# Retention's last steps: where VectorE splits the first pieces of the gated output's operand

### What does this kernel compute?

```python
def step(state, inp):                      # retention, one chunk, each of 4 heads
    qi, ki, vi = inp
    scores = jnp.einsum('bhnd,bhmd->bhnm', qi, ki) * intra_decay
    o = jnp.einsum('bhnm,bhme->bhne', scores, vi) + \
        jnp.einsum('bhnd,bhde->bhne', qi * q_decay, state)
    state = chunk_decay * state + jnp.einsum('bhmd,bhme->bhde', ki * k_decay, vi)
    return state, o
...
o_ret = from_chunks(head_layernorm(o_ret)) * jax.nn.silu(r_g)
y_gla = o_gla @ w_gla_out                  # the next stage's first product
y_ret = o_ret @ w_ret_out
```

### Which lines change?

In the last step (e = 31) VectorE now does `weights(31)` first and then splits pieces 0 and 1; pieces 2 to 5 are split behind that step's norm and gate, and pieces 6 and 7 behind the norm of the last outputs. Before, pieces 0 to 3 were split at the end of step 30 and pieces 4 to 7 at the end of step 31. The order on the other engines and of the loads is the same.

```diff
             for e in range(RS):
                 weights(e)
+                if e == RS - 1:
+                    mixed_lo(dve, 0)
+                    mixed_lo(dve, 1)
                 if e >= 2 and e <= RS - HEADS:
                     gate(e - 2)
                 if e:
                     outputs(e - 1)
                 if e > RS - HEADS:
                     gate(e - 2)
 ...
-                if e >= MIXED_STEP:
-                    for i in range(4 * (e - MIXED_STEP), 4 * (e - MIXED_STEP) + 4):
-                        mixed_lo(dve, i)
+            for i in range(2, 6):
+                mixed_lo(dve, i)
             outputs(RS - 1)
+            for i in range(6, 8):
+                mixed_lo(dve, i)
             gate(RS - 2)
             for i in range(8, 12):
                 mixed_lo(dve, i)
```

### What did one profiled run look like?

The page is one execution under the profiler, slowest core; times in us unless marked ns, Lnnn a source line. Parts: engine busy times, 40 slices in busy tenths (PEclk is TensorE's granted clock), DMA queues, the critical chain, the costliest instruction groups (busy, mean ns, idle before and its releaser), DMA issues. The chain is left out here.

```text
span 2298.7 us, 26902 instructions
## 1 busy us (share of the span) xinstructions
PE 2255.8 (98%) x10174; PEld 1825.6 (79%) x10174; DVE 1207.0 (53%) x1257; ACT 614.9 (27%) x969; POOL 1636.5 (71%) x992
## 2 busy tenths in 40 slices
PE   8999999999999999999998999999999999999998
PEld 7888888888888888876665888878778888878887
DVE  7322222245018887844445434333877777785473
ACT  4323333222112222211112211114444444431211
POOL 5787777745446655577674468862999999989894
PEclk9999999999999999999999999999999999999999
DMA  4233333334422333265556556643122222245444
GB/s 177 101 110 110 110 110 110 110 117 156 163 104 97 106 105 115 92 199 173 164 161 209 192 203 214 223 167 124 59 74 83 83 84 89 88 144 210 146 142 151
DMA packets 174708, 308.95 MB, mean 134 GB/s; under 512 B 12224, under 2 KB 90304, under 8 KB 174592
## 3 DMA queue, kind: packets, MB, share of 16 engines
q1 hardware_dynamic: 174160, 306.27, 39.7%
q10 hardware_dynamic: 432, 1.11, 0.1%
HBM read 217.16 MB, written 90.18 MB: 134 GB/s over the span
## 5 line engine op out<-in xcount | busy, mean ns | idle before, releaser
L407 PE MATMUL psum<-act_hi,w_hi 128*128 128x512 f32 x1272 | 505.1, 397 | 3.2 <-POOL w_lo L2800 1.2
L409 PE MATMUL psum<-act_hi,w_lo 128*128 128x512 f32 x1272 | 496.7, 391 | 0.0
L408 PE MATMUL psum<-act_lo,w_hi 128*128 128x512 f32 x1272 | 495.4, 389 | 0.0
L441 POOL TENSOR_TENSOR w_hi<-w_raw,zero_col 128x1024 fp32r<-128x1024 f32 x101 | 208.6, 2065 | 231.8 <-PE psum L409 222.7
L444 POOL TENSOR_TENSOR w_lo<-w_raw,w_hi 128x1024 fp32r<-128x1024 f32 x101 | 275.2, 2724 | 7.9
L407 PEld LDWEIGHTS psum<-act_hi,w_hi 128*128 128x128 f32 x1272 | 239.0, 188 | 51.8 <-POOL w_lo L2800 2.5
L409 PEld LDWEIGHTS psum<-act_hi,w_lo 128*128 128x128 f32 x1272 | 238.7, 188 | 51.4
L408 PEld LDWEIGHTS psum<-act_lo,w_hi 128*128 128x128 f32 x1272 | 239.2, 188 | 47.2
L1315 POOL TENSOR_TENSOR k_lev<-e_t,g_x 128x896 f32<-128x896 f32 x32 | 96.4, 3011 | 127.6 <-ACT e_t L1262 92.4
L407 PE MATMUL psum<-w_hi,act_hi 128*128 128x512 f32 x416 | 162.3, 390 | 1.7 <-POOL w_lo L444 1.4
L408 PE MATMUL psum<-w_lo,act_hi 128*128 128x512 f32 x416 | 161.9, 389 | 0.0
(11 more groups left out here) (279 smaller groups left out, 4614.9 us busy)
## 6 DMA issues: line engine op xcount, KB each, us to landing
w_raw<-in_w_stream SPq DMA_DIRECT2D x225, 512.0 KB, 4.1
proj_scratch<-stage SPq DMA_DIRECT2D x40, 512.0 KB, 5.3
r_x<-proj_scratch SPq DMA_DIRECT2D x64, 256.0 KB, 3.1
value_scratch<-stage SPq DMA_DIRECT2D x24, 512.0 KB, 3.4
proj_scratch<-side_out SPq DMA_DIRECT2D x48, 256.0 KB, 3.0
d_raw<-ffn_scratch SPq DMA_DIRECT2D x44, 256.0 KB, 3.7
ffn_scratch<-u_lin_v SPq DMA_DIRECT2D x20, 512.0 KB, 5.8
r_v<-value_scratch SPq DMA_DIRECT2D x32, 256.0 KB, 3.1
```

What stands on the lines that cost most here:

```text
L407: nc.tensor.matmul(o, s_hi, m_hi, start=start, stop=False)
L408: nc.tensor.matmul(o, s_hi, m_lo, start=False, stop=False)
L409: return nc.tensor.matmul(o, s_lo, m_hi, start=False, stop=stop)
L441: nc.gpsimd.tensor_tensor(w_hi[:, j, :], w_raw[:, j, :], zero_col[:, :].to_broadcast((P, D)), ALU.add).then_inc(sem["hi_split"], 1)
```

### How fast was the old version?

| what | value |
|---|---|
| time, median of 3 runs | 2300.47 us (2300.45 to 2307.55) |
| the profiled execution's own time | 2300.63 us |
| its span in the profile | 2298.7 us |
| PE (matmul) busy | 2255.8 us, 98% |
| PEld (weight load) busy | 1825.6 us, 79% |
| VectorE (DVE) busy | 1207.0 us, 53% |
| ScalarE (ACT) busy | 614.9 us, 27% |
| GpSimd (POOL) busy | 1636.5 us, 71% |

### What happened to the run time?

New time over old: 1.002, so close to no change.

| | before | after |
|---|---|---|
| time, median of 20 runs each | 2301.86 us | 2307.82 us |
| ratio after / before | | 1.002, 95% interval 1.0013 to 1.0026 |
| profiled execution's own time / span | 2300.63 / 2298.7 us | 2309.07 / 2307.1 us |

The account below looks back on a forecast made before the run. The prediction took the split pieces' reloads through four buffers as the bound: a slip of 2.4 to 3.9 us plus perhaps half a microsecond of slow matmuls, summed as 2300.5 + 3.5 = 2304 us, 8 in 10 between 2300 and 2308.5.

Parts of the forecast that it names:

- The wait for the scores goes away, but the end does not come 5 us earlier.: Last decayed scores: TensorE's 5.01 us wait should go, but the next product still needs all sixteen split pieces.
- Piece 2 is split 2.4 us late.: VectorE, behind one step's norm and gate: piece 2 split at about 1246.4 instead of 1244.0; 6, 10, 14 inherit this.
- the 2.8 us of the estimate: VectorE's norm and gate ahead of piece 2: predicted 2.8 us without the scores, 3.1 with them.
- Piece 6 loses up to 1.5 us more behind the last norm, which waits for ScalarE.: VectorE's last norm waits for ScalarE behind copies of pieces 6 and 7, delaying piece 6 up to 1.5 us more.
- Nothing between gives slack, so pieces 14 and 15 inherit 2.4 to 3.9 us.: Reloads up to piece 14: no slack, so the first product's second half ends 2.4 to 3.9 us later.
- the prediction's case for a faster kernel: Loads land sooner, piece 14 no later, clock holds after the removed wait: 2298 us; no chance of its own given.
- Shorter waits add half a microsecond of slow matmuls.: TensorE, in several places: shorter waits may add some slow matmuls, half a microsecond.
- TensorE carries it to the end.: From the first product's second half on, TensorE is busy nearly always, so the 2.4 to 3.9 us slip lasts.

### Why was the prediction right?

Predicted were 2304 us, 3.5 above before, between 2300 and 2308.5; measured were 2307.82 us and a ratio of 1.002 (1.0013 to 1.0026), 3.0 to 6.0 us. The main cause: the operand's sixteen pieces pass through four buffers, each reloaded only when its piece has been split. The change splits pieces 2 and 3 behind a norm and a gate, and 6 and 7 behind one norm more, so the loads that take their buffers (6, 7, 10, 11, 14 and 15) are issued 2.8 to 4.1 us later, counted from the last scores. TensorE no longer waits 5.0 us for the scores; it waits 4.0 us for the gate and 4.5 us for split pieces instead. The stretch from the last scores to the end of the next product's operand pass grew from 26.99 to 29.97 us. With the reloads left out, the same change shortened it from 26.66 to 23.70.

- *The wait for the scores goes away, but the end does not come 5 us earlier.* Right, and shown: with the scores alone put ahead of all four splits, the wait of 5.0 us vanished, another of 5.4 us for the gate behind the splits took its place, and the ratio was 1.0 (0.9991 to 1.0009). The prediction gave the reloads alone as the reason; that run waited for no split piece, so there the work that VectorE still had to do before the gate was reason enough. The Trainium skill, Perfetto Trace Analysis, section Optimization Strategies, advises to optimize the engines that block the critical path when the matmul engine is idle; this trace agrees only as far as the word critical goes, since the longest wait of the stretch was worth nothing alone.
- *Piece 2 is split 2.4 us late.* Counted from the last scores it began 7.17 us in before (1244.03 - 1236.86) and 10.03 after (1247.39 - 1237.36): 2.9 us. Those 0.5 us are the term that was sized too small: pieces 0 and 1 came one by one, and the second split ended 7.28 us after the scores (1243.95 + 0.69 - 1237.36) instead of 6.74 (1242.28 + 1.32 - 1236.86); the norm and gate behind it took the 2.8 us of the estimate (1247.39 - 1244.56).
- *Piece 6 loses up to 1.5 us more behind the last norm, which waits for ScalarE.* It did: the rstd ran behind the copies of pieces 6 and 7, VectorE stood 2.70 us for it, and piece 6 was split 4.1 us later than before, 1.3 more than piece 2. But this part alone is not needed for the loss: with 6 and 7 ahead of that norm and 2 and 3 late, the stretch was longer still, 30.74 us, and the time 1.0017 of before. With 2 and 3 at once and only 6 and 7 behind the norm, it was 28.50 us and the ratio 0.9999.
- *Nothing between gives slack, so pieces 14 and 15 inherit 2.4 to 3.9 us.* Right for piece 15, which ends the stretch: its copy began 27.45 us after the scores, against 24.39 before, 3.1 us later, and the end 2.98. Too much for piece 14, whose copy came 1.7 us later (25.46 against 23.77). Some slack there was: its load took 3.5 us from issue to copy and that of piece 15 took 4.1, where both took 4.9 before. Loads that land sooner were the prediction's case for a faster kernel; they gave back only a part.
- *Shorter waits add half a microsecond of slow matmuls.* They did not. The granted clock was 0.53 over 5.4 us behind the wait before; behind the wait after it was 0.64 over 3.6 us and 0.93 over the next 6.0. By that the slow matmuls cost about 2.5 us before and 1.7 after (estimates: 5.4 x 0.47, and 3.6 x 0.36 + 6.0 x 0.07). From 1257 to 1266 us, among waits of 0.4 to 1.3 us, the clock stayed at 1.00.
- *TensorE carries it to the end.* Right, as far as the profiles go. Counted matmul by matmul against the profile of before, the profiled run of the change lagged by 3.5 us at 1277 us, of which 0.5 were there when the last scores began, and by nearly as much (3.45 us) at 2050 us. In five further profiles (the change in three parts or mixtures, and both orders without the reloads) the lag at 1277 us was still there at the end, within 0.3 us.
- *What the prediction did not have.* In the one profile after, 1.1 us were regained at 2054 us and 6.1 us lost between 2075 and 2088 us, in the last product, where TensorE waited 3.9 us for VectorE's splits (`d_lob`) and then ran at a lower clock (0.87 as a mean from 2077 to 2090 us). No other profile here shows this. Whether the change brings it on more often was not tried. Single runs of either kernel spread by 7 to 8 us: the fastest differ by 3.3 us (2300.32 and 2303.66), which fits the stretch, but 11 of the 20 runs with the change lie more than 4 us above their fastest, and 5 of the 19 before. So 3.0 us is the part that is shown; what the ratio's 4.6 us (0.002 x 2300.5) has beyond it, 1.6 us, stays open, and that the median still fell within the range, 0.7 us below its upper end, is in part luck.

### What carries over to other kernels?

Where a busy engine waits on an in-order helper, look at what else that helper must still deliver before the same end: here a wait of 5 us lay wholly in the shadow of the helper's other work and of a ring of buffers. A small operation that frees a buffer is the start of the next load, so to put it behind something else delays that load, and the delay passes on from round to round: for one buffer here, 2.8 us at its first reload and 3.1 at its last split. A ring with spare buffers might take it up; that was not tried. To see whether a ring sets the end, leave out its reloads in both orders and compare: here the sign of the change turned around.

### What did the runs show of the hardware?

TensorE's clock fell after each of the two long waits, the old one and the new. Windows of the two kernels (columns: window, length, PE busy, PE loads, VectorE, ScalarE, GpSimd, granted clock, DMA share, GB/s), before:

```profile
1245.60:1251.00 5.40, 5.40 (x8) 2.27 (x9) 4.54 (x8) 2.80 (x6) 0.00 (x0) 0.53 0.72 209
```

after:

```profile
1247.40:1251.00 3.60, 3.38 (x12) 2.79 (x13) 3.27 (x7) 0.63 (x1) 0.00 (x0) 0.64 0.42 124
```

Behind 5.0 us of idling the two groups of the last outputs took 2.08 and 3.50 us, at a mean granted clock of 0.53, mostly the 1.2 GHz level; unhindered they took 1.02 and 1.88. Behind the 3.96 us after the change it was 0.64 over 3.6 us, a mix of both levels. The Trainium skill, TensorE: Matmul & The Clock Gate, section Part 1: The HAM clock gate (the "warmup" mystery), names the same two levels, 1.2 GHz after idling and 2.4 GHz when busy; these rows agree.

VectorE's subtraction of one 128x512 piece took 0.69 us while GpSimd stood. Of two that took 2.90 us, the first took 2.30, for most of it beside GpSimd's split of weights (1269.30 to 1271.71), and the second, behind that split, 0.68. That the two engines hinder each other is not shown by this alone. Timeline of DVE, after (start us, duration, line, operation, count, [idle before <-releaser]):

```profile
1265.47 0.69 DVE L1947 TENSOR_TENSOR act_lo<-a_raw,act_hi 128x512 fp32r<-128x512 f32 x1 [1.29 <-ACT act_hi L1941]
1269.96 2.90 DVE L1947 TENSOR_TENSOR act_lo<-a_raw,act_hi 128x512 fp32r<-128x512 f32 x2 [3.80 <-ACT act_hi L1941]
```
